# Output product of a trunk layer: two weight chunks in one product of 512 columns, and the norms' steps between half units

## The chip, the cores and the metric

The kernel runs on one core of a Trainium2 chip. The metric is the device time of one execution in microseconds (us), the median of several executions. The engines are named as in the profile: PE is TensorE (PEld its weight loads), DVE VectorE, ACT ScalarE, POOL GpSimd, SP SyncE, which here only issues transfers.

## The reference, cut to what matters

One trunk layer over 640 tokens (512 of a prompt, 8 streams of 16), model width 1024. Three recurrent branches are merged, the merged rows are multiplied by `w_out`, normed, added to the input, normed again and fed to a SwiGLU channel mixer:

```
merged = g0 * (y_a @ w_br_ssd) + g1 * (y_b @ w_br_gla) + g2 * (y_c @ w_br_ml)
mix = merged @ w_out                                    # (640, 1024) @ (1024, 1024)
x = x + g1 * rmsnorm(mix, g_post_mix)
h = rmsnorm(x, g_pre_ffn) * (1 + sc2) + sh2
f = (silu(h @ w_ffn_gate) * (h @ w_ffn_up)) @ w_ffn_down
y = x + g2 * rmsnorm(f, g_post_ffn)
```

The change is in the product with `w_out` and in the place of the two norms behind it. All is in float32; the kernel splits each operand into a high and a low part in a rounded 32-bit form and makes three products (high with low, low with high, high with high), which one PSUM bank sums.

## The kernel before, in words

**Projection** runs all large products in one sequence of units. A unit is one PSUM bank: for the output product one token tile of 128 rows by 256 output columns, which is 8 slices of the inner dimension by 3 products, 24 matmuls (lines 459, 460, 461). The stationary operand is the activation (`pj_act_hi`, `pj_act_lo`), the moving one the weight chunk of 256 columns. Units alternate between two banks, and the unit two places later needs the eviction of this one. Chunks 0 and 1 of `w_out` lie in the two ordinary weight slots (`pj_hi`, `pj_lo`), chunks 2 and 3 in a third and fourth slot, which are parts of a tile of the merge stage (`mg_yt_hi`, `mg_yt_lo`). A chunk is loaded by SP, its high part is made by ACT in two halves (line 370), its low part by DVE (line 379); these are the *splits*. The output product has 20 units, tile by tile, in each tile the four chunks: tile 0 is units 0 to 3, tile 4 units 16 to 19. Behind it comes the channel mixer's first product, units of 24 matmuls of 320 columns (lines 452 to 454), on chunks *up 0*, *up 1* and *up 2*.

**Norm** takes each tile's evictions (`take`, line 2798, ACT) into `no_mix`, of which there are two buffers, and then goes through four steps per tile:

- *root*: ACT sums the squares (line 2804), POOL makes the inverse root (2828, 2830);
- *sum*: DVE scales by root and gate and adds the input (2843, 2847), ACT sums the squares again (2808), POOL makes the root again;
- *scale*: DVE writes the normed rows `no_h` (2852);
- *turn*: PE transposes them (2881, eight transposes), DVE scales and shifts (2861, 2864), ACT and DVE split the result into the high and low activation of the channel mixer (2813, 2869).

**The order** is a list (`plan`, in `layer`), made by hand, of units and steps; each engine runs through it in that order and waits on semaphores where it needs another. A step behind unit u so stands behind unit u's own eviction on ACT, and in front of the next unit on PE. Before the change step k of tile t stands behind unit 3 + 4t + k of the output product, and those of tile 4 behind its last unit and the first three of the channel mixer:

```
v = u - u_out - 3
plan += [(norm, s) for k, s in enumerate(norm.STEPS) if v == 4 * (k // 4) + k % 4]
```

The splits of a chunk stand with the first unit after the last use of its slot (`self.splits` in `tabulate`), in front of that unit's eviction on ACT and DVE.

Of the kernel before, what the change touches and what calls it, by code (L numbers as in the profile page):

```python
# [219 lines left out]
class Chunk:  # L220


    def __init__(self, kind, how, pieces, dst=0, units=None):
        self.kind, self.how, self.pieces, self.dst = kind, how, pieces, dst
        self.n_units = units or (4 if kind == "CM" else NT)


class Projection:
# [29 lines left out]

    def tabulate(self):
# [23 lines left out]
        for n, c in enumerate(self.chunks):  # L283
# [139 lines left out]
    def multiply(self, pe, u):  # L423
# [4 lines left out]
        if c.how == "wino":  # L428
            pe.wait_ge(self.lo_done, self.index[n, x] + 1)
        elif u == self.first[n]:  # L430
            pe.wait_ge(self.lo_done, self.index[n, self.last_job[n]] + 1)
        if self.rank[u]:
            pe.wait_ge(self.read[self.bank[u]], self.rank[u])
# [21 lines left out]
        else:  # L455
            tok = slice(x * P, (x + 1) * P)
            out = self.out(u)[:, 0:CW]
            for k in range(KT):
                nc.tensor.matmul(out, ahi[:, k, tok], lo[:, k], start=(k == 0), stop=False)  # L459
                nc.tensor.matmul(out, alo[:, k, tok], hi[:, k], start=False, stop=False)  # L460
                last = nc.tensor.matmul(out, ahi[:, k, tok], hi[:, k], start=False, stop=(k == KT - 1))  # L461
        last.then_inc(self.acc_full, 1)

    def ring_free(self, eng, u):
        r = self.ring[u]
        stored = self.cm_stored if self.how(u) in self.CM else self.tm_stored
        if r >= self.RING:
            eng.wait_ge(stored[r % self.RING], 16 * (r // self.RING))
# [5 lines left out]
    def act_unit(self, act, u):  # L474
# [4 lines left out]
        for k, q in self.splits[u]:  # L479
            self.split_hi(act, k, q)  # L480
        if u >= 1:
            self.act_late(act, u - 1)
        if u >= 2:
            self.act_store(act, u - 2)
            if self.units[u - 2][1] == 6 and self.how(u - 2) == "wino":
                self.ffn.split_hi(act, 2 * self.chunks[self.units[u - 2][0]].dst + 1, self.units[u - 2][0], 2)
# [11 lines left out]
        elif c.how in ("copy_tm", "silu_tm"):  # L498
            out = self.tm_out[:, self.ring[u] % self.RING, :]
            act.wait_ge(self.acc_full, u + 1)  # L500
            self.ring_free(act, u)
            if c.how == "copy_tm":
                nc.scalar.activation(out, acc[:, 0:CW], ACT.Copy).then_inc(read, 1)
            else:
                nc.scalar.activation(out, acc[:, 0:CW], ACT.Tanh, scale=0.5).then_inc(self.tanh_done, 1)
# [7 lines left out]
        elif c.how == "out":  # L513
            act.wait_ge(self.acc_full, u + 1)
            self.norm.take(act, x, c.dst, acc[:, 0:CW], read)
# [6 lines left out]
    def act_late(self, act, u):  # L522
        how = self.how(u)
        if how == "bias_tm":
            out = self.tm_out[:, self.ring[u] % self.RING, :]
# [10 lines left out]
    def act_store(self, act, u):  # L536
# [8 lines left out]
        elif c.how in self.TM:  # L545
# [3 lines left out]
            act.dma_start(self.pm[x * P:(x + 1) * P, c.dst:c.dst + CW], self.tm_out[:, r % self.RING, :]  # L549
                          ).then_inc(self.tm_stored[r % self.RING], 16)  # L550

    def dve_unit(self, dve, u):
# [3 lines left out]
        for k, q in self.splits[u]:  # L556
            self.split_lo(dve, k, q)
        acc, read = self.out(u), self.opening_read if u in self.OPENING else self.read[self.bank[u]]
        if c.how == "silu_tm":
            out = self.tm_out[:, self.ring[u] % self.RING, :]  # L560
            dve.wait_ge(self.tanh_done, self.nth[u] + 1)
            nc.vector.scalar_tensor_tensor(out, out, 1.0, acc[:, 0:CW], ALU.add, ALU.mult).then_inc(read, 1)
        elif c.how == "bias_tm":
            out = self.tm_out[:, self.ring[u] % self.RING, :]
# [4 lines left out]
            at = c.dst - S_MO  # L569
            nc.vector.tensor_tensor(out, acc[:, 0:CW], self.mo_bias[:, at:at + CW], ALU.add).then_inc(read, 1)  # L570
# [2164 lines left out]
class Norm(Stage):  # L2735
# [57 lines left out]
    def take(self, act, t, c, acc, read):  # L2793
# [4 lines left out]
        self.nc.scalar.activation(self.mix[:, t % 2, c:c + CW], acc, ACT.Copy).then_inc(read, 1)  # L2798
# [420 lines left out]
def spread(plan, stage, steps, units, apart=None):  # L3219

    done = 0
    for n, u in enumerate(units):
        plan.append((None, u))
# [9 lines left out]
def lead(plan, stage, units):  # L3233

    for n, u in enumerate(units):
        plan.append((None, u))
# [4 lines left out]
def layer(nc, products, consts, masks, act_hi, act_lo, proj, a, outs, c_t, mod, scratch, shared, x_rows, y_rows):  # L3241
# [8 lines left out]
    u_gr, u_mq = u_gv + 20, first("copy_cm", 4)  # L3250
# [10 lines left out]
    with ExitStack() as keep:  # L3261
# [17 lines left out]
        with ExitStack() as own:  # L3279
            ssd = Ssd(nc, area(own, "ss_", early, ("st_out",)), consts, masks, mx, par, (x_tm, b_tm, bc_cm), small_tm, pm,  # L3280
                      (a["ssd_dt_bias"][0], a["ssd_a_log"][0], a["ssd_d"][0]), a["state_ssd"][0], outs[3][0, 0],
                      outs[9][0], ys[0], landed(("tm",), u_z + 20, "z"))
    with ExitStack() as own:
        gla = Gla(nc, area(own, "gl_", second, ("s_out0", "s_out1", "s_out2", "s_out3")), consts, mx, small_cm, pt, pm, a["gla_w_gate"][0], a["gla_b_gate"][0],
                  a["state_gla"][0], outs[4][0, 0], outs[10][0], ys[1], landed(("tm", "cm"), u_gv + 20, "gv"),
                  landed(("tm",), u_gr + 20, "gr"))
    with ExitStack() as own:
        mlstm = Mlstm(nc, area(own, "ml_", late, ("pc_out", "c_out0", "c_out1", "c_out2")), consts, masks, mx, small_tm, pt, pm, a["ml_b_i"][0], a["ml_b_f"][0],
                      a["state_mlstm_c"][0], a["state_mlstm_n"][0], a["state_mlstm_m"][0], [o[0, 0] for o in outs[5:8]],
                      [o[0] for o in outs[11:14]], ys[2], landed(("tm", "cm"), u_mv + 20, "mv"),  # L3290
                      landed(("tm",), u_mo + 20, "mo"))
# [27 lines left out]
    for k, s in enumerate(rest):  # L3319
        plan += [(None, u_z + k), (conv, s)]  # L3320
    plan.append((small, small.STEPS[0]))
    u_ssd = u_z + len(rest)
    split = ssd.STEPS.index(("b", 0, 0)) + 1
    spread(plan, ssd, ssd.STEPS[:split], range(u_ssd, u_qk + 2))
    spread(plan, ssd, ssd.STEPS[split:], range(u_qk + 2, u_gr - 1))
    lead(plan, gla, range(u_gr - 1, u_gr + 4))
    spread(plan, gla, gla.STEPS, range(u_gr + 4, u_mo - 1))
    split = mlstm.STEPS.index(("head", 0, 3)) + 1
    lead(plan, mlstm, range(u_mo - 1, u_mo + 4))
    spread(plan, mlstm, mlstm.STEPS[:split], range(u_mo + 4, u_br + 2))  # L3330
# [244 lines left out]
```

## Time and profile before

| | |
|---|---|
| median of 3 executions | 1734.71 us (1734.28 to 1734.72) |
| the profiled execution | 1736.12 us, its span 1734.3 us |
| PE busy | 1688.9 us, 97% of the span |
| DVE, ACT, POOL busy | 1015.5, 645.2, 86.1 us |
| granted TensorE clock, mean | 0.995 |
| output product, first matmul to the first of the channel mixer | 1226.87 to 1290.19 us |

The profile counts an engine as busy while an instruction of it runs. Matmuls overlap, so the time that a matmul costs is the distance from its start to the start of the next one, not its duration. Times in the timeline are from the span's start.

### The profile page before, as it was taken

How to read it: one execution, taken by the hardware profiler on the slowest of the kernel's cores; microseconds unless marked ns; L12 is line 12 of the kernel's file. 1: busy time of each engine (PE TensorE's matmuls, PEld its weight loads, DVE VectorE, ACT ScalarE, POOL GpSimd, SP SyncE). 2: the span in 40 equal slices, each digit the busy share in tenths (PEclk: the TensorE clock that was granted, in tenths of full speed). 3: DMA queues.
4: the chain of work that ended last, by engine and by line, in shares of the span. 5: the costliest groups of instructions: out<-in, count | busy, mean ns of one | idle time of the engine just before them, and what ended most of it. 6: DMA issues, size and time to landing. Idle time of an engine off the chain costs nothing.

```text
span 1734.3 us, 30744 instructions
## 1 busy us (share of the span) xinstructions
PE 1688.9 (97%) x12016; PEld 1582.0 (91%) x12016; DVE 1015.5 (59%) x1878; ACT 645.2 (37%) x1336; POOL 86.1 (5%) x160
## 2 busy tenths in 40 slices
PE   6999999999999999999999999999999999999997
PEld 4889998888999998999998899999999999999996
DVE  3745356644655554434543434555667788878886
ACT  4423334333433332233433343322343343343342
POOL 0000000000222220000000000000010000000001
PEclk8999999999999999999999999999999999999999
DMA  9862323575534346844456756445341223233224
GB/s 342 300 227 87 119 90 101 173 213 171 177 130 132 107 133 213 251 145 151 144 163 206 258 169 227 153 154 167 90 134 50 73 75 97 74 97 91 80 74 158
DMA packets 242080, 259.91 MB, mean 150 GB/s; under 512 B 15271, under 2 KB 221031, under 8 KB 239888
## 3 DMA queue, kind: packets, MB, share of 16 engines
q1 hardware_dynamic: 213550, 228.88, 41.5%
q10 hardware_dynamic: 28386, 29.06, 4.9%
q8 instruction: 96, 1.57, 0.4%
q14 instruction: 48, 0.39, 0.1%
HBM read 196.73 MB, written 61.17 MB: 149 GB/s over the span
## 4 chain that ended last, share of the span: by engine, by line
PE 57%; issue 29%; PEld 3%; DVE 3%; DMA 3%; SPq 1%; DVEq 1%; ACT 1%; POOLq 0%; POOL 0%; ACTq 0%; PEldq 0%
PE pj_acc L452 10%; PE pj_acc L454 9%; PE pj_acc L453 9%; PE pj_acc L459 5%; PE pj_acc L460 5%; PE pj_acc L461 5%; PE mx L1895 2%; PEld pj_acc L454 1%; PEld pj_acc L452 1%; PEld pj_acc L453 1%; DMA pj_raw<-in_w_in 1%; PE mx L2429 1%; PE mx L2383 1%; DMA hd_w<-in_w_ada 1%; PE mx L2374 1%
## 5 line engine op out<-in xcount | busy, mean ns | idle before, releaser
L452 PE MATMUL pj_acc<-pj_act_hi,pj_lo 128*128 128x320 f32 x1176 | 378.6, 322 | 2.2 <-DVE pj_lo L379 1.0
L454 PE MATMUL pj_acc<-pj_act_hi,pj_hi 128*128 128x320 f32 x1176 | 363.3, 309 | 0.0
L453 PE MATMUL pj_acc<-pj_act_lo,pj_hi 128*128 128x320 f32 x1176 | 363.1, 309 | 0.0
L459 PE MATMUL pj_acc<-pj_lo,pj_act_hi 128*128 128x256 f32 x880 | 254.7, 289 | 1.2 <-DVE pj_lo L379 0.7
L460 PE MATMUL pj_acc<-pj_hi,pj_act_lo 128*128 128x256 f32 x880 | 248.8, 283 | 0.0
L461 PE MATMUL pj_acc<-pj_hi,pj_act_hi 128*128 128x256 f32 x880 | 248.8, 283 | 0.0
L452 PEld LDWEIGHTS pj_acc<-pj_act_hi,pj_lo 128*128 128x128 f32 x1176 | 220.9, 188 | 23.5 <-issue 19.9
L453 PEld LDWEIGHTS pj_acc<-pj_act_lo,pj_hi 128*128 128x128 f32 x1176 | 221.1, 188 | 3.8 <-issue 3.3
L454 PEld LDWEIGHTS pj_acc<-pj_act_hi,pj_hi 128*128 128x128 f32 x1176 | 220.7, 188 | 0.0
L379 DVE TENSOR_TENSOR pj_lo<-pj_raw,pj_hi 128x1024 fp32r<-128x1024 f32 (+1 forms) x136 | 165.5, 1220 | 75.9 <-ACT pj_hi L370 72.4
L459 PEld LDWEIGHTS pj_acc<-pj_lo,pj_act_hi 128*128 128x128 f32 x880 | 168.4, 191 | 11.5 <-issue 10.4
L460 PEld LDWEIGHTS pj_acc<-pj_hi,pj_act_lo 128*128 128x128 f32 x880 | 168.5, 192 | 0.6 <-issue 0.5
L461 PEld LDWEIGHTS pj_acc<-pj_hi,pj_act_hi 128*128 128x128 f32 x880 | 168.4, 191 | 0.0
L370 ACT ACTIVATE pj_hi<-pj_raw 128x1024 fp32r<-128x1024 f32 (+1 forms) x136 | 141.6, 1051 | 41.2 <-PE pj_acc L454 30.4
L406 ACT ACTIVATE pj_hi<-pj_raw 128x512 fp32r<-128x512 f32 (+1 forms) x136 | 92.2, 698 | 152.3 <-PE mx L3085 81.3
L413 DVE TENSOR_TENSOR pj_lo<-pj_raw,pj_hi 128x512 fp32r<-128x512 f32 (+1 forms) x136 | 103.5, 774 | 17.5 <-ACT pj_hi L406 13.3
L3018 PE MATMUL mx<-ff_t_hi,pj_lo 128*128 128x320 f32 x304 | 94.0, 309 | 0.3 <-issue 0.3
L3020 PE MATMUL mx<-ff_t_hi,pj_hi 128*128 128x320 f32 x304 | 93.9, 309 | 0.0
L3019 PE MATMUL mx<-ff_t_lo,pj_hi 128*128 128x320 f32 x304 | 93.9, 309 | 0.0
L452 PE MATMUL pj_acc<-mg_yt_hi,pj_lo 128*128 128x320 f32 x256 | 79.7, 311 | 1.0 <-DVE mg_yt_lo L2684 1.0
L454 PE MATMUL pj_acc<-mg_yt_hi,pj_hi 128*128 128x320 f32 x256 | 79.1, 309 | 0.0
L453 PE MATMUL pj_acc<-mg_yt_lo,pj_hi 128*128 128x320 f32 x256 | 79.1, 309 | 0.0
(431 smaller groups left out, 3128.1 us busy)
## 6 DMA issues: line engine op xcount, KB each, us to landing
pj_raw<-in_w_in SPq DMA_DIRECT2D x50, 1024.0 KB, 5.6
ar_w<-in_w_ada SPq DMA_DIRECT2D x16, 1024.0 KB, 7.4
pm<-pj_tm_out ACTq DMA_DIRECT2D x100, 128.0 KB, 2.6
pj_raw<-in_w_ffn_gate SPq DMA_DIRECT2D x22, 512.0 KB, 4.0
pj_raw<-in_w_ffn_up SPq DMA_DIRECT2D x22, 512.0 KB, 5.3
pj_raw<-in_w_ffn_down SPq DMA_DIRECT2D x11, 1024.0 KB, 5.0
hd_w<-in_w_ada SPq DMA_DIRECT2D x16, 512.0 KB, 11.8
pt<-pj_cm_out ACTq DMA_DIRECT2D x48, 160.0 KB, 2.1
```

Of the source, the lines that this page charges most:

```text
L370: self.nc.scalar.activation(hi[:, k, 0:w], raw[:, k, 0:w], ACT.Copy).then_inc(self.hi_done, 1)
L379: self.nc.vector.tensor_tensor(lo[:, k, 0:w], raw[:, k, 0:w], hi[:, k, 0:w].bitcast(F32), ALU.subtract).then_inc(self.lo_done, 1)
L413: self.nc.vector.tensor_tensor(self.block(self.lo, n, q), self.block_source(n, q), self.block(self.hi, n, q).bitcast(F32), ALU.subtract).t ...
L452: nc.tensor.matmul(out, lo[:, k, col], ahi[:, k, tok], start=(k == 0), stop=False)
L453: nc.tensor.matmul(out, hi[:, k, col], alo[:, k, tok], start=False, stop=False)
L454: last = nc.tensor.matmul(out, hi[:, k, col], ahi[:, k, tok], start=False, stop=(k == KT - 1))
L459: nc.tensor.matmul(out, ahi[:, k, tok], lo[:, k], start=(k == 0), stop=False)
L460: nc.tensor.matmul(out, alo[:, k, tok], hi[:, k], start=False, stop=False)
L461: last = nc.tensor.matmul(out, ahi[:, k, tok], hi[:, k], start=False, stop=(k == KT - 1))
L3018: nc.tensor.matmul(out, wlo[:, k], ahi[:, k], start=(k == 0), stop=False)
L3019: nc.tensor.matmul(out, whi[:, k], alo[:, k], start=False, stop=False)
L3020: last = nc.tensor.matmul(out, whi[:, k], ahi[:, k], start=False, stop=(k == 3))
```

## The change

It does four things.

- Chunks of `w_out` get a *mate*, and the list of chunks now begins 1, 0, 2, 3, so that column chunk 0 lies in slot 0 and chunk 1 in slot 1. A unit whose chunk has a mate is *wide*: 512 columns, one bank, 24 matmuls (lines 492 to 494 of the new kernel), and one eviction of 512 columns. Chunks 1 and 0 stay apart for token tiles 0 and 1 and are wide for tiles 2 to 4; chunks 2 and 3 are wide for all five tiles.
- The units of the output product are now 12: 0 and 1 (chunk 1, tiles 0 and 1), 2 and 3 (chunk 0, tiles 0 and 1), 4 and 5 (chunks 2 and 3 together, tiles 0 and 1), then two wide units for each of tiles 2, 3 and 4.
- A wide unit has two places in the plan, its first four slices and its last four (*half a* and *half b*), and steps can stand between them on PE. ACT and DVE do the splits at half a and the eviction at half b. Counting places, v = 0 to 3 are the four narrow units and v = 4 to 19 the halves of the eight wide ones; the steps of tile t begin behind place 5, 8, 11, 15 and 19.
- The first unit of a token-major chunk waits for the chunk's first half in front of slice 0 and for the second in front of slice 4, not for both in front of slice 0.

```diff
-    def __init__(self, kind, how, pieces, dst=0, units=None):
+    def __init__(self, kind, how, pieces, dst=0, units=None, mate=None):
...
+    def wide(self, u):
+        n, x = self.units[u]
+        return self.chunks[n].mate is not None and (x >= 2 or n != self.first_of("out"))
+    def part(self, stage, u):
+        return (1 if stage else 0) if self.wide(u) else None
+    def span(self, u):
+        c = self.chunks[self.units[u][0]]
+        return (min(c.dst, self.chunks[c.mate].dst), 2 * CW) if self.wide(u) else (c.dst, CW)
...
-                self.splits[u_out + 1] += [(n, 0), (n, 1)]
+                self.splits[u_out + 1 + far] += [(n, 0), (n, 1)]
...
+    def weights_in(self, pe, u, k):
+        n = self.units[u][0]
+        own = self.chunks[n].mate if self.wide(u) else n
+        if u == self.first[own] and k % 4 == 0:
+            pe.wait_ge(self.lo_done, self.index[own, k // 4] + 1)
...
-        elif u == self.first[n]:
+        elif u == self.first[n] and c.kind == "CM":
             pe.wait_ge(self.lo_done, self.index[n, self.last_job[n]] + 1)
-        if self.rank[u]:
+        if self.rank[u] and part != 1:
             pe.wait_ge(self.read[self.bank[u]], self.rank[u])
...
-            out = self.out(u)[:, 0:CW]
-            for k in range(KT):
+            out = self.out(u)[:, 0:self.span(u)[1]]
+            if self.wide(u) and self.slot[n] < 2:
+                hi, lo = (w[:].rearrange("p s k c -> p k s c") for w in (self.hi, self.lo))
+                out = out.rearrange("p (s c) -> p s c", s=2)
+            elif self.wide(u):
+                hi, lo = (w[:, :, 0:2 * CW] for w in self.merge.yt[0])
+            for k in range(KT) if part is None else range(4 * part, 4 * part + 4):
+                self.weights_in(pe, u, k)
...
-        self.nc.scalar.activation(self.mix[:, t % 2, c:c + CW], acc, ACT.Copy).then_inc(read, 1)
+        self.nc.scalar.activation(self.mix[:, t % 2, span[0]:span[0] + span[1]], acc[:, 0:span[1]], ACT.Copy
+                                  ).then_inc(read, 1)
...
-    for u in range(u_out, len(proj.units)):
-        plan.append((None, u))
-        v = u - u_out - 3
-        plan += [(norm, s) for k, s in enumerate(norm.STEPS) if v == 4 * (k // 4) + k % 4]
+    for v, slot in enumerate(slots(u_out, len(proj.units))):
+        plan.append(slot)
+        part, u = slot
+        plan += [(norm, s) for k, s in enumerate(norm.STEPS) if v == (5, 8, 11, 15, 19)[k // 4] + k % 4]
...
-    chunks += [Chunk("TM", "out", [(0, CW, cols(a["w_out"][0], n * CW))], n * CW) for n in range(4)]
+    for n, c in enumerate((1, 0, 2, 3)):
+        chunks.append(Chunk("TM", "out", [(0, CW, cols(a["w_out"][0], c * CW))], c * CW,
+                            mate=len(chunks) + 1 if n % 2 == 0 else None))
...
-    order += [(base - 4 + c, t) for t in range(NT) for c in range(4)]
+    order += [(base - 4 + c, t) for c in range(3) for t in range(2)]
+    order += [(base - 4 + c, t) for t in range(2, NT) for c in (0, 2)]
```

How this moves instructions shows at three places. Each row is a place in the engine's order, the line, the operation, what is written from what, and the shape. First ACT in the middle of the output product, before the change: four evictions (2798) to a tile, the root's squares (2804) one eviction behind the turn's two copies (2813).

```order
848 L2798 ACTIVATE no_mix<-pj_acc 128x256 x2
849 L2813 ACTIVATE pj_act_hi<-no_yf 128x4x128 x2
850 L2798 ACTIVATE no_mix<-pj_acc 128x256
851 L2804 ACTIVATE no_junk,no_stat<-no_mix 128x1024
852 L2798 ACTIVATE no_mix<-pj_acc 128x256
853 L2808 ACTIVATE no_junk,no_stat<-no_mix 128x1024
```

And ACT after it, from the root of tile 0 to the turn of tile 2 (evictions are now line 2842, squares 2849 and 2853, the turn's copies 2858).

```order
849 L2849 ACTIVATE no_junk,no_stat<-no_mix 128x1024
850 L2853 ACTIVATE no_junk,no_stat<-no_mix 128x1024
851 L2842 ACTIVATE no_mix<-pj_acc 128x512
852 L2858 ACTIVATE pj_act_hi<-no_yf 128x4x128 x2
853 L2849 ACTIVATE no_junk,no_stat<-no_mix 128x1024
854 L2842 ACTIVATE no_mix<-pj_acc 128x512
855 L2853 ACTIVATE no_junk,no_stat<-no_mix 128x1024
856 L2842 ACTIVATE no_mix<-pj_acc 128x512
857 L2858 ACTIVATE pj_act_hi<-no_yf 128x4x128 x2
858 L2849 ACTIVATE no_junk,no_stat<-no_mix 128x1024
859 L2853 ACTIVATE no_junk,no_stat<-no_mix 128x1024
860 L2842 ACTIVATE no_mix<-pj_acc 128x512
861 L2858 ACTIVATE pj_act_hi<-no_yf 128x4x128 x2
```

The root of tiles 1 and 2 now stands directly behind the turn of the tile before, although that tile's last eviction (851, 856) is already ahead of the turn. Second, ACT at the end of the output product after the change: three splits of *up 0* and *up 1* (387) now stand together, between the eviction in front of the last and the turn of tile 3; before they stood apart, one and then two, with an eviction between.

```order
864 L2853 ACTIVATE no_junk,no_stat<-no_mix 128x1024
865 L2842 ACTIVATE no_mix<-pj_acc 128x512
866 L387 ACTIVATE pj_hi<-pj_raw 128x1024 x3
867 L2858 ACTIVATE pj_act_hi<-no_yf 128x4x128 x2
868 L2842 ACTIVATE no_mix<-pj_acc 128x512
869 L2849 ACTIVATE no_junk,no_stat<-no_mix 128x1024
```

Third, PE at the first turn after the change: it stands inside a wide unit of tile 2, between two products of the same bank; before it stood between units of 256 columns.

```order
7026 L493 MATMUL pj_acc<-pj_hi,pj_act_lo 128x512
7027 L494 MATMUL pj_acc<-pj_hi,pj_act_hi 128x512
7028 L2926 MATMUL mx<-table,no_h 128x128 x8
7029 L492 MATMUL pj_acc<-pj_lo,pj_act_hi 128x512
7030 L493 MATMUL pj_acc<-pj_hi,pj_act_lo 128x512
```

## Rows read from the trace of the kernel before

**Rows 1.** The page: each engine's busy time; line 459 (busy, mean ns, idle before).

```profile
PE 1688.9 (97%) x12016; PEld 1582.0 (91%) x12016; DVE 1015.5 (59%) x1878; ACT 645.2 (37%) x1336; POOL 86.1 (5%) x160
...
L459 PE MATMUL pj_acc<-pj_lo,pj_act_hi 128*128 128x256 f32 x880 | 254.7, 289 | 1.2 <-DVE pj_lo L379 0.7
```

**Rows 2.** Windows: us, busy (x) of PE, PEld, DVE, ACT, POOL, clock, DMA share, GB/s.

```profile
1226.87:1290.19 63.32, 61.37 (x514) 60.70 (x513) 40.46 (x47) 28.86 (x52) 6.05 (x17) 1.00 0.32 98
1290.19:1321.59 31.40, 29.87 (x203) 28.92 (x201) 23.27 (x28) 16.68 (x24) 1.49 (x4) 1.00 0.23 73
```

**Rows 3.** What PE waited for, 1226 to 1323 us: total, times, longest.

```profile
PE mx L2881 <- DVE no_h L2852: 1.5, 2, 1.2
```

**Rows 4.** PE timeline: start us, us; first and last of 96 matmuls, and the turns.

```profile
1248.82 0.37 PE L459 MATMUL pj_acc<-mg_yt_lo,pj_act_hi 128*128 128x256 f32 x1
...
1260.21 0.28 PE L461 MATMUL pj_acc<-mg_yt_hi,pj_act_hi 128*128 128x256 f32 x1
1260.34 1.09 PE L2881 MATMUL mx<-table,no_h 128*128 128x128 f32 x8
1261.19 0.36 PE L459 MATMUL pj_acc<-mg_yt_lo,pj_act_hi 128*128 128x256 f32 x1
...
1272.71 1.10 PE L2881 MATMUL mx<-table,no_h 128*128 128x128 f32 x8
```

**Rows 5.** PE timeline, channel mixer: first and last of 60 matmuls of 512 columns.

```profile
1412.97 0.40 PE L3083 MATMUL mx<-pj_lo,ff_f 128*128 128x512 f32 x1
...
1426.35 0.39 PE L3085 MATMUL pj_acc<-pj_hi,ff_f 128*128 128x512 f32 x1
```

**Rows 6.** Timeline around PE's first wait of the output product.

```profile
1229.62 0.28 PE L461 MATMUL pj_acc<-pj_hi,pj_act_hi 128*128 128x256 f32 x1
1229.94 0.38 ACT L2798 ACTIVATE no_mix<-pj_acc 128x256 f32<-128x256 f32 x1 [0.44 <-PE pj_acc L461]
1230.64 0.39 PE L459 MATMUL pj_acc<-pj_lo,pj_act_hi 128*128 128x256 f32 x1 [0.73 <-DVE pj_lo L379]
```

**Rows 7.** Timeline of tile 1's norm and of its turn, on ACT and DVE.

```profile
1252.55 1.06 ACT L2804 ACTIVATE no_junk<-no_mix 128x1024 f32<-128x1024 f32 x1
1254.73 1.28 DVE L2843 SCALAR_TENSOR_TENSOR no_mix<-no_mix,no_stat,no_gate 128x1024 f32<-128x1024 f32 x1 [1.82 <-POOL no_stat L2830]
1259.53 0.75 DVE L2852 TENSOR_SCALAR no_h<-no_mix,no_stat 128x1024 f32<-128x1024 f32 x1 [2.22 <-POOL no_stat L2830]
1263.93 0.63 ACT L2813 ACTIVATE pj_act_hi<-no_yf 128x512 fp32r<-128x512 f32 x1 [0.75 <-DVE no_yf L2864]
1264.47 0.36 ACT L2798 ACTIVATE no_mix<-pj_acc 128x256 f32<-128x256 f32 x1
```

**Rows 8.** Groups by line: ACT's copy of 512 columns out of PSUM, the nearest in kind.

```profile
L2137 ACT ACTIVATE ml_ct_b<-mx 128x512 f32<-128x512 f32 x32 | 17.5, 602 | 6.8 <-PE mx L2429 6.4
```

**Rows 9.** DVE timeline at the end of the output product.

```profile
1285.64 0.75 DVE L2852 TENSOR_SCALAR no_h<-no_mix,no_stat 128x1024 f32<-128x1024 f32 x1
1286.30 2.35 DVE L379 TENSOR_TENSOR pj_lo<-pj_raw,pj_hi 128x1024 fp32r<-128x1024 f32 x2
```

**Rows 10.** PE timeline, the turn of tile 3, and the channel mixer's wait.

```profile
1286.44 1.09 PE L2881 MATMUL mx<-table,no_h 128*128 128x128 f32 x8 [1.22 <-DVE no_h L2852]
...
1321.59 0.41 PE L452 MATMUL pj_acc<-pj_act_hi,pj_lo 128*128 128x320 f32 x1 [0.99 <-DVE pj_lo L379]
```

**Rows 11.** Windows of PE alone: us, busy (x), granted clock, DMA share, GB/s.

```profile
24.00:26.00 2.00, 1.07 (x16) 1.00 1.06 387
26.00:28.00 2.00, 0.00 (x0) 0.93 1.04 388
...
36.00:38.00 2.00, 1.94 (x7) 0.51 1.07 366
```

**Rows 12.** Windows at the kernel's end, columns as in rows 2.

```profile
1722.00:1724.00 2.00, 0.56 (x3) 0.14 (x1) 1.85 (x3) 1.34 (x4) 1.63 (x4) 1.00 0.00 0
1726.00:1728.00 2.00, 0.00 (x0) 0.00 (x0) 1.86 (x4) 0.00 (x0) 0.00 (x0) 0.89 0.70 262
```

More of the change, by code:

```diff
@@ L478, in act_unit @@
         c = self.chunks[n]
[L479 to L486, printed above, removed]
+        if part != 1:
+            for k, q in self.splits[u]:
+                self.split_hi(act, k, q)
+            if u >= 1:
+                self.act_late(act, u - 1)
+            if u >= 2:
+                self.act_store(act, u - 2)
+                if self.units[u - 2][1] == 6 and self.how(u - 2) == "wino":
+                    self.ffn.split_hi(act, 2 * self.chunks[self.units[u - 2][0]].dst + 1, self.units[u - 2][0], 2)
+        if part == 0:
+            return
         acc, read = self.out(u), self.opening_read if u in self.OPENING else self.read[self.bank[u]]
@@ L514, in act_unit @@
             act.wait_ge(self.acc_full, u + 1)
-            self.norm.take(act, x, c.dst, acc[:, 0:CW], read)
+            self.norm.take(act, x, self.span(u), acc, read)
         elif c.how == "wino":
@@ L605, in landed @@
             stored, hows = (self.tm_stored, self.TM) if kind == "tm" else (self.cm_stored, self.CM)
-            total = sum(self.how(u) in hows for u in range(last))
-            for r in range(self.RING):
+            total, size = sum(self.how(u) in hows for u in range(last)), len(stored)
+            for r in range(size):
                 if total > r:
-                    eng.wait_ge(stored[r], 16 * ((total - r + self.RING - 1) // self.RING))
+                    eng.wait_ge(stored[r], 16 * ((total - r + size - 1) // size))
     def sp_unit(self, sp, u):
@@ L3221, in spread @@
     done = 0
-    for n, u in enumerate(units):
-        plan.append((None, u))
+    for n, unit in enumerate(units):
+        plan.append(unit)
         upto = (n + 1) * len(steps) // len(units)
@@ L3233, in lead @@
 def lead(plan, stage, units):
-    for n, u in enumerate(units):
-        plan.append((None, u))
+    for n, unit in enumerate(units):
+        plan.append(unit)
         if n == len(units) - 3:
@@ L3318, in layer, with slots @@
     rest = conv.STEPS[n_conv:]
-    for k, s in enumerate(rest):
-        plan += [(None, u_z + k), (conv, s)]
+    def slots(start, stop):
+        return [(part, u) for u in range(start, stop) for part in ((None, "rest") if proj.wide(u) else (None,))]
+    opened = slots(u_z, u_qk + 2)
+    for s in rest:
+        plan += [opened.pop(0), (conv, s)]
     plan.append((small, small.STEPS[0]))
-    u_ssd = u_z + len(rest)
     split = ssd.STEPS.index(("b", 0, 0)) + 1
-    spread(plan, ssd, ssd.STEPS[:split], range(u_ssd, u_qk + 2))
@@ L3345, in layer @@
         plan += [(ffn, s) for s in ffn.STEPS if (v == (10, 15, 17, 18, 19)[s[1]] if s[0] == "last" else u == at[s[0]] + ((3, 4, 6, 8, 9)[s[1]] if s[0] == "turned" else 0))]
[L3346 removed]
+    assert [(s, u) for s, u in plan if s in (None, "rest")] == slots(0, len(proj.units))
     for stage in (conv, ada, small, ssd, gla, mlstm, merge, norm, ffn):
```

112 lines of the change are left out of this document (62 added, 50 removed).

## The prediction

> **What bounds the kernel now.** I read the engines' busy times first: PE is busy 97% of the span, no other engine above 59% [rows 1]. So a change pays by what it takes from PE's own work or from its waits, and costs by the waits that it makes. The windows then give the stretch that is touched: the output product takes 63.3 us, of which PE stands still for 2.0, and the first 31.4 us of the channel mixer hold another 1.5 [rows 2]. The list of waits names them: 1.5 us in front of the transposes, for the normed rows of line 2852, for the turns of tiles 3 and 4 [rows 3], and 0.7 for a chunk's low part, in the output product [rows 1, 6]; and 1.0 in the channel mixer, again for a low part [rows 10].
>
> What a matmul costs is seen only from start to start. 96 matmuls of 256 columns start between 1248.82 and 1260.21, 0.120 us apart [rows 4]. 60 matmuls of 512 columns, with the same roles of stationary and moving operand, start between 1412.97 and 1426.35, 0.227 us apart [rows 5]. Neither is a new kind.
>
> What decides, I think, is the timeline of one tile's norm [rows 7]. Tile 1's root begins on ACT at 1252.55; the normed rows are written from 1259.53 for 0.75 us; the transposes start at 1260.34 [rows 4]. This **chain** is 7.8 us long and goes ACT, POOL, DVE, ACT, POOL, DVE, PE, each waiting for the one before (POOL ends DVE's 1.82 and 2.22 us of idle time). From the first transpose to the point at which ACT is free of the turn's two copies it is 4.1 us (1260.34 to 1264.47) [rows 4, 7]. Before the change the turns of tiles 1 and 2 are 12.37 us apart on PE (1260.34, 1272.71) [rows 4], the work of four units and eight transposes. Turn plus chain are 4.2 + 7.8 = 12.0 us (0.1 for the drain ahead of the root). So the chain just fits under PE's work, with 0.4 us to spare.
>
> **The matmuls.** The output product had 20 x 24 = 480 matmuls at 0.120, 57.6 us. It has 96 at 0.120 and 192 at 0.227, 11.5 + 43.6 = 55.1. That is **-2.5 us**, 13 ns for each pair joined. The Trainium skill ("TensorE: Matmul & The Clock Gate", section "Back-to-back issue gap") gives an isolated gap of columns over 2.4 GHz plus about 2.5 ns, which by an estimate from it makes 109 and 216 ns, so joining would save 2.6 ns a pair, 0.5 us in all, and the sum would be up to 2.0 us higher. The rows show 120 ns where it says 109, so the measurement decides.
>
> **The opening.** PE's second unit waited for chunk 1's neighbour: from the last start of unit 0 at 1229.62 to 1230.64, 0.9 us beyond the usual step (the 0.73 of idle time, and what the last matmul's duration of 0.28 covers of it) [rows 6]. In the new order unit 1 uses the same chunk as unit 0, and the next chunk is needed at 1232.6, its second half at 1234.1. Both low halves were there at 1230.6 [rows 6]; the second now stands behind an eviction on ACT, and I put it at about 1232.6. Chunks 2 and 3 are due at 1238.4 and four high halves behind each other, at 0.97 to 1.05 us each, with DVE behind them, end about 1237. That is **-1.0 us**, between -1.1 and 0. The waits for half a chunk that the earlier token-major products get can only save, and hardly that: the first products of all token-major units together show 1.2 us of idle time in the whole kernel, 0.7 of it the wait above [rows 1].
>
> **Tile 3's old wait.** PE stood idle for 1.2 us, 1.4 with what the last matmul's duration covers as above, because DVE wrote the normed rows only at 1285.64, behind a split of *up 0* [rows 9, 10]. The splits now come behind line 2852. **-1.4 us**.
>
> **The new turns.** Here I set PE's work between two turns against turn plus chain. A half unit is 12 x 0.227 = 2.72 us. The eviction of 512 columns is taken at 0.60 us, from ACT's copy of the same size out of PSUM [rows 8]; 0.38 for 256 columns [rows 6] and 0.76 for two of them are the bounds. It starts 0.2 us after the matmul's step has ended (1229.62 + 0.12 to 1229.94) [rows 6].
>
> - Tile 0: its last eviction follows place 5, which ends at 1226.87 + 11.5 + 5.4 = 1243.8. Eviction, drain and chain give 1243.8 + 0.2 + 0.6 + 0.1 + 7.8 = 1252.5. PE reaches the turn three halves later, at 1252.0. Wait 0.5.
> - Tile 1: its eviction is long done, but on ACT its root stands behind tile 0's two copies. Turn to turn is 12.0 us. PE has the transposes, 0.85 us [rows 4], and three halves, 8.2: 9.0. Wait **3.0**.
> - Tile 2: the same three halves, the same 12.0. Wait **3.0**.
> - Tile 3: four halves, 0.85 + 10.9 = 11.7; its last eviction also stands between turn and root, so 12.0 + 0.6 = 12.6. Wait 0.9.
>
> Together **+7.4 us**. At the end of the output product that is -2.5 - 1.0 - 1.4 + 7.4 = +2.5: the channel mixer starts at 1292.7 instead of 1290.2.
>
> **Behind it.** ACT now has three splits of *up 0* and *up 1* between eviction and turn of tile 3. DVE does three low halves behind line 2852, some 1.14 us apart [rows 9], about 1289.0 to 1292.5, and only then the turn's steps, although PE's transposes are over at 1290. ACT's second copy so ends near 1296, tile 4's last eviction 0.6 later; the second unit of the channel mixer wants that bank at 1296.2 and waits 0.4. Tile 4's chain, with the split of *up 1* ahead of it on DVE, ends near 1305.5, and PE, three units of 3.5 us on, waits some 2 us there and in front of the third unit together, where before it was 0.3 beyond the usual. **+1.8 us**, between 1.0 and 2.5. SP is passed by one transfer: the load for the channel mixer's last product now stands behind tile 4's store, some 6 us later, and is wanted tens of us after; nothing. From 1321.6 on PE's time is its own work (its wait there stays), so the shift lasts to the end.
>
> The sum is 2.5 + 1.8 = **+4.3 us** on the profiled span of 1734.3 us. That execution took 1736.1 us, 1.4 above the median; the difference goes onto the median of 1734.7: **1739.0 us**. A pace of 0.213 or 0.240 us instead of 0.227 would move this by only 0.3 either way, since from turn 0 to turn 3 the chain sets the pace and a faster matmul only waits longer.
>
> **The rivals.**
>
> 1. *The chain stays hidden* (the other side). Turn 1 and 2 would find their rows ready, if ACT's root did not start behind the copies or the chain were shorter than in rows 7. All turn waits gone, the sum is -2.5 - 1.0 - 1.4 = -4.9: 1729.8 us. It decides at turn to turn: at 9.0 us on PE there is no wait, and up to 4.9 us of waits in all the change still gains. Against it speak the order on ACT and that no step of the chain is shortened. 0.06.
> 2. *The channel mixer takes the lateness up.* Its first 31 us are paced by DVE and ACT in turn, as PE's wait of 1.0 for *up 2* shows [rows 10]. If these are ahead when PE comes late, 1.0 to 1.8 us go: 1737.2 to 1738.0 us. For: this wait exists. Against: tile 4's steps, which lie ahead of that split on DVE, are late as well. 0.19.
> 3. *The clock falls in a wait of 3 us.* After PE had stopped from 25.2 to 28.4 the granted clock was 0.93 of full in the window at 26 to 28 and 0.50 (the level of 1.2 GHz) until the window at 36 to 38, some 10.2 us [rows 11]. That would cost 5.1 us, less the next turn's wait which it swallows (3.0 or 0.9): 1741.1 to 1743.2 us. Against it: PE had been half idle before that stop, while at the kernel's end, after dense work, the last matmul runs at 1722.2 and the window at 1726 to 1728 still has 0.89 [rows 12]. 0.10. The same page of the Trainium skill (section "Why this matters for your kernels") warns of idle gaps between bursts of matmuls as what lowers the clock; by that rule this case would be the likeliest, and I keep it at a tenth because of rows 12.
>
> **How the numbers follow.** The forecast has 0.65, with 3.2 to 5.3 us of loss by its bounds (1737.9 to 1740.0). About 0.2% of the time, 3.5 us, is what a measurement can tell; a twentieth of the forecast's 0.65 lies below it. Slower by over 0.2%: 0.60 + 0.10 + a little of rival 2, 0.74. Within: 0.20. Faster: 0.06. The range must reach to rival 2 and into rival 3: 1737.0 to 1742.0 us; rival 1 and the dear half of rival 3 are left out.
>
> **What would show it.** In the changed kernel's waits, line 2926 on DVE's line 2897 with some 8 us in total, two of them near 3.0. Matmuls of 512 columns 0.227 us apart; no wait in the first four units; first turn near 1252.5, the next two 12.0 us apart; the channel mixer's first matmul near 1292.7; the granted clock 1.00 in all of it. The prediction is wrong if the turns are 9 to 10 us apart (then rival 1), if the mixer's third and fourth unit follow without a gap (rival 2), or if a window near 1263 or 1275 shows half the clock (rival 3).

## The result and the profile after

The changed kernel takes 1740.49 us in the median of 7 executions (1737.75 to 1740.78), the kernel before 1734.13 us in 7 (1733.26 to 1734.72): a ratio of 1.0033, 95% interval 1.0024 to 1.0042. By this ratio the loss is 5.7 us; the two medians are 6.4 us apart, the two means 5.6. 4.3 us were forecast, and 1740.5 lies in the range. The profiled execution took 1737.75 us, the least of the seven.

Two stretches hold the loss. The windows of the changed kernel, from the output product's first matmul to the channel mixer's first, and from there to the mixer's wait for *up 2* (us, then busy time of PE, PEld, DVE, ACT, POOL, granted clock, DMA share, GB/s), answer to [rows 2]:

```profile
1223.61:1290.02 66.41, 62.00 (x323) 51.91 (x321) 39.43 (x45) 27.64 (x43) 6.06 (x17) 0.97 0.30 88
1290.02:1323.19 33.17, 30.32 (x201) 28.91 (x200) 24.29 (x30) 17.13 (x24) 1.49 (x4) 1.00 0.26 80
```

The output product went from 63.32 to 66.41 us, +3.1 (forecast +2.5), the mixer's first part from 31.40 to 33.17, +1.8 (forecast +1.8). Behind them the span is 412.8 us in this trace and 412.7 in that of before. The two stretches together are 4.9 us longer in this trace, and 6.2 us in the second trace of the changed kernel (below); the loss of 5.7 us lies between. The span as a whole is only 1.7 us longer here because this execution came to the output product 3.3 us earlier; that is chance, as a second trace of the kernel before shows below. So from here on I compare these two stretches, which repeat to 0.01 us in the kernel before (in the changed one they differ with the clock, see below), and use the ratios for the verdicts.

PE's waits in the stretch, and the five turns with PE's idle time ahead of each, answer to [rows 3, 4, 10]:

```profile
PE mx L2926 <- DVE no_h L2897: 5.6, 5, 2.7
PE pj_acc L477 <- DVE pj_lo L396: 1.0, 1, 1.0
PE pj_acc L477 <- issue: 0.7, 2, 0.4
```

```profile
1249.44 1.09 PE L2926 MATMUL mx<-table,no_h 128*128 128x128 f32 x8 [0.18 <-DVE no_h L2897]
...
1261.55 1.52 PE L2926 MATMUL mx<-table,no_h 128*128 128x128 f32 x8 [2.66 <-DVE no_h L2897]
...
1273.67 1.10 PE L2926 MATMUL mx<-table,no_h 128*128 128x128 f32 x8 [1.13 <-DVE no_h L2897]
...
1286.28 1.09 PE L2926 MATMUL mx<-table,no_h 128*128 128x128 f32 x8 [0.43 <-DVE no_h L2897]
...
1302.79 1.09 PE L2926 MATMUL mx<-table,no_h 128*128 128x128 f32 x8 [1.18 <-DVE no_h L2897]
```

The turns of tiles 0, 1 and 2 are 12.11 and 12.12 us apart, that of tile 3 follows 12.61 later: 12.0, 12.0 and 12.6 were worked out. Why the wait at tile 2 is 1.13 and not 2.7 shows in the granted clock (windows of 1 us, columns as above):

```profile
1261.00:1262.00 1.00, 0.45 (x4) 0.45 (x5) 0.49 (x1) 0.00 (x0) 0.00 (x0) 1.00 0.91 299
1262.00:1263.00 1.00, 1.00 (x7) 1.00 (x6) 0.69 (x1) 0.00 (x0) 0.00 (x0) 0.53 1.01 414
1263.00:1264.00 1.00, 1.00 (x4) 0.81 (x3) 0.96 (x2) 0.23 (x1) 0.00 (x0) 0.50 0.24 90
1264.00:1265.00 1.00, 1.00 (x3) 0.72 (x3) 0.91 (x2) 0.40 (x1) 0.00 (x0) 0.50 0.00 0
1265.00:1266.00 1.00, 1.00 (x5) 0.81 (x4) 0.90 (x3) 0.76 (x2) 0.00 (x0) 0.76 0.00 0
```

Behind the wait of 2.66 us the clock fell to half (1.2 GHz) for some 3.4 us. PE's work there took longer, and the wait at tile 2's turn was shorter by as much: the turns did not move.

The chain of tile 1 on ACT and DVE shows what set them, and answers to [rows 7]:

```profile
1251.65 0.63 ACT L2858 ACTIVATE pj_act_hi<-no_yf 128x512 fp32r<-128x512 f32 x1 [3.35 <-DVE no_yf L2909]
...
1253.03 0.63 ACT L2858 ACTIVATE pj_act_hi<-no_yf 128x512 fp32r<-128x512 f32 x1 [0.75 <-DVE no_yf L2909]
1253.75 1.06 ACT L2849 ACTIVATE no_junk<-no_mix 128x1024 f32<-128x1024 f32 x1
...
1255.94 1.29 DVE L2888 SCALAR_TENSOR_TENSOR no_mix<-no_mix,no_stat,no_gate 128x1024 f32<-128x1024 f32 x1 [1.54 <-POOL no_stat L2875]
...
1260.74 0.75 DVE L2897 TENSOR_SCALAR no_h<-no_mix,no_stat 128x1024 f32<-128x1024 f32 x1 [2.22 <-POOL no_stat L2875]
```

Tile 0's turn starts at 1249.44, ACT is done with its second copy and starts tile 1's root at 1253.75, 4.3 us on; the transposes start 7.8 us after that. ACT stood idle for 3.35 us ahead of the first copy, with tile 1's last eviction already made and its root waiting in line behind the turn.

### The profile page after: what moved, and what is told of

It reads as the page before. It is cut to its first block, busy times and chain, and to the rows that moved or that the text cites. A ratio compares the mean times of both kernels' runs of the same rounds, so it can differ in the third digit from the quotient of the medians.

```text
span 1736.0 us, 30335 instructions
## 1 busy us (share of the span) xinstructions
PE 1688.4 (97%) x11824; PEld 1572.5 (91%) x11824; DVE 1015.9 (59%) x1878; ACT 644.8 (37%) x1328; POOL 86.2 (5%) x160
## 4 chain that ended last, share of the span: by engine, by line
PE 57%; issue 30%; PEld 3%; DVE 3%; DMA 2%; SPq 1%; ACT 1%; DVEq 1%; POOLq 0%; POOL 0%; ACTq 0%; PEldq 0%
PE pj_acc L477 10%; PE pj_acc L479 9%; PE pj_acc L478 9%; PE pj_acc L492 5%; PE pj_acc L493 5%; PE pj_acc L494 5%; PE mx L1939 2%; PEld pj_acc L479 1%; PEld pj_acc L477 1%; PEld pj_acc L478 1%; DMA pj_raw<-in_w_in 1%; PE mx L2427 1%; PE mx L2418 1%; PE mx L2473 1%; DMA hd_w<-in_w_ada 1%
## 5 line engine op out<-in xcount | busy, mean ns | idle before, releaser
L492 PE MATMUL pj_acc<-pj_lo,pj_act_hi 128*128 128x256 f32 (+1 forms) x856 | 251.1, 293 | 0.5
L493 PE MATMUL pj_acc<-pj_hi,pj_act_lo 128*128 128x256 f32 (+1 forms) x856 | 245.1, 286 | 0.0
L494 PE MATMUL pj_acc<-pj_hi,pj_act_hi 128*128 128x256 f32 (+1 forms) x856 | 245.0, 286 | 0.0
L492 PEld LDWEIGHTS pj_acc<-pj_lo,pj_act_hi 128*128 128x128 f32 x856 | 164.3, 192 | 11.6 <-issue 10.4
L493 PEld LDWEIGHTS pj_acc<-pj_hi,pj_act_lo 128*128 128x128 f32 x856 | 164.2, 192 | 1.6 <-issue 0.5
L494 PEld LDWEIGHTS pj_acc<-pj_hi,pj_act_hi 128*128 128x128 f32 x856 | 164.1, 192 | 1.1
```

## The experiments

### The changed kernel and the kernel before, once more

No edit.

> The changed kernel once more, beside the others on the same chip. The chain theory (the norm's chain of 7.8 us and ACT's 4.2 us of turn set turns 1 and 2, 12.0 us apart) expects 4.3 to 6 us over the kernel before, with waits of about 3 us at the turn of tile 1 and 1 to 3 us at that of tile 2. The clock theory (half the clock after the wait of 3 us is a part of the loss) expects a window at half the clock right behind tile 1's turn in this profile again, and a spread of some 3 us over the executions.

> The kernel before, profiled once more. It settles what in the two traces is the change and what differs from execution to execution ahead of the output product: in its first trace PE waits 1.3 us for a state's load near 385 us, in those of the changed kernels not. If that wait belongs to the order of instructions it is here again; if it is chance it may be gone, and the product's start moves by as much. The stretch of the output product must be 63.3 us again, the channel mixer's first part 31.4 us.

The changed kernel took 1739.95 us in 5 executions, a ratio of 1.0035 (1.0023 to 1.0048) to the kernel before. In its trace the clock fell again, but behind the wait of tile 2. The turns of tiles 1, 2 and 3, a window behind the first of them and two at the fall:

```profile
1263.08 1.09 PE L2926 MATMUL mx<-table,no_h 128*128 128x128 f32 x8 [2.66 <-DVE no_h L2897]
...
1275.18 1.94 PE L2926 MATMUL mx<-table,no_h 128*128 128x128 f32 x8 [2.71 <-DVE no_h L2897]
...
1289.20 1.10 PE L2926 MATMUL mx<-table,no_h 128*128 128x128 f32 x8 [0.26 <-DVE no_h L2897]
```

```profile
1264.00:1265.00 1.00, 1.00 (x7) 0.82 (x6) 0.91 (x2) 0.00 (x0) 0.00 (x0) 1.00 0.67 266
...
1275.00:1276.00 1.00, 0.82 (x4) 0.82 (x5) 0.12 (x1) 0.00 (x0) 0.00 (x0) 0.62 0.90 348
1276.00:1277.00 1.00, 1.00 (x7) 1.00 (x6) 0.69 (x1) 0.00 (x0) 0.00 (x0) 0.50 0.69 283
```

Here it cost: the turns of tiles 2 and 3 are 14.02 us apart and not 12.61, since only a short wait was there to take it up, and the two stretches together are 100.95 us, against 99.58 in the first trace. The expectation that the fall would be behind tile 1's turn again was a miss: the wait there is 2.66 us, as in the first trace, and the clock stayed at 1.00 behind it. So the length of the wait alone does not decide, and which of the two waits the fall follows differs from execution to execution. The expected spread of some 3 us was another miss; these five executions lie within 1.5 us (1739.16 to 1740.68), the first seven within 3.0.

The kernel before took 1734.23 us in 11 executions (ratio 1.0002, 0.9993 to 1.0011). Its second trace has the stretches of the first to 0.01 us, but begins the output product at 1223.84 and not 1226.87:

```profile
1223.84:1287.16 63.32, 61.36 (x515) 60.69 (x513) 40.47 (x47) 28.86 (x52) 6.05 (x17) 1.00 0.33 98
1287.16:1318.56 31.40, 29.87 (x203) 28.91 (x201) 23.27 (x28) 16.68 (x24) 1.49 (x4) 1.00 0.23 73
```

The wait of 1.3 us near 385 us was absent in it. The 3.3 us ahead of the output product are therefore put down to the execution and not to the change.

### The root ahead of the turn

```diff
-    STEPS = [(k, t) for t in range(NT) for k in ("root", "sum", "scale", "turn")]
+    STEPS = [("root", 0), ("sum", 0), ("scale", 0), ("root", 1), ("turn", 0),
+             ("sum", 1), ("scale", 1), ("root", 2), ("turn", 1), ("sum", 2),
...
+    PLACES = (5, 6, 7, 8, 8, 9, 10, 11, 11, 12, 13, 14, 15, 16, 17, 18, 19, 20, 21, 22)
...
-        plan += [(norm, s) for k, s in enumerate(norm.STEPS) if v == (5, 8, 11, 15, 19)[k // 4] + k % 4]
+        plan += [(norm, s) for k, s in enumerate(norm.STEPS) if v == norm.PLACES[k]]
```

> Only the root of tiles 1 and 2 is moved, on all engines, from behind the turn of the tile before to just ahead of it. Chain theory: ACT's 4.2 us of turn no longer stand ahead of the root, but DVE's do, to 5.0 us behind the turn's first transpose, and from there the chain is 5.6 us: turns 10.6 us apart instead of 12.0, with 9.0 us of work between, so waits of 1.4 us instead of 3.0, twice. That is 3.3 us less than the changed kernel, about 1.0 to 2.5 us over the kernel before. Rival, that the turns wait for something else than ACT's order (the evictions, POOL, the x1 store): the waits stay at 3 us and the time that of the changed kernel.

1735.73 us in 11 executions, ratio 1.0012 (1.0003 to 1.0021): 4.2 us less than the changed kernel in the same session. The turns of tiles 1 and 2:

```profile
1260.53 1.09 PE L2930 MATMUL mx<-table,no_h 128*128 128x128 f32 x8 [1.03 <-DVE no_h L2901]
...
1270.99 1.09 PE L2930 MATMUL mx<-table,no_h 128*128 128x128 f32 x8 [1.11 <-DVE no_h L2901]
```

They are 10.46 us apart (10.6 expected), with waits of 1.0 and 1.1 us (1.4 expected). The two stretches are 63.05 + 33.17 = 96.22 us, 3.4 under the first trace of the changed kernel (3.3 expected). With waits of 1.1 us the clock stayed at 1.00. Only ACT's order changes by this edit: PE and DVE have no work in a root, and POOL takes its steps in the same sequence as before. That one step's place, with no instruction added or taken away, makes up most of the loss: ACT's order was the cause.

### A shorter chain

```diff
-            act.wait_ge(E("x1"), t + 1)
-            nc.scalar.activation(self.junk[:], self.mix[:, t % 2], ACT.Square, accum_out=self.stat[:, t, 3:4])
-            act.drain().then_inc(E("squared"), 1)
...
-        if kind in ("root", "sum"):
+        if kind == "root":
...
-            dve.wait_ge(E("root"), 2 * t + 2)
+            dve.drain()
...
-            nc.vector.tensor_scalar(self.h[:], self.mix[:, t % 2], self.stat[:, t, 5:6], None, ALU.mult).then_inc(E("h"), 1)
+            nc.vector.tensor_scalar(self.h[:], self.mix[:, t % 2], self.stat[:, t, 2:3], None, ALU.mult).then_inc(E("h"), 1)
```

> The changed kernel without the second norm's root: ACT's second sum of squares and POOL's second root are left out, and the normed rows are scaled with the first root, so the output is another one. Chain theory: the chain loses 2.2 us, turn to turn is 9.9 us, the waits at the turns of tiles 1 and 2 fall from 3.0 to 0.9, those of tiles 0, 3 and 4 go, and the time is some 8 us under the changed kernel, about 1732 us. Rival, that evictions of 512 columns, the pace of the matmuls or the transposes inside a unit cost the time: no more than 2 us under the changed kernel.

1731.00 us in 11 executions, ratio 0.9981 (0.9972 to 0.9989), 9 us under the changed kernel's 1739.95 (8 expected). The two stretches take 61.06 + 30.91 = 91.97 us, 7.6 under the first trace of the changed kernel. The turns are 9.98 us apart (9.9 expected), with waits of 0.5 and 0.6:

```profile
1259.99 1.09 PE L2924 MATMUL mx<-table,no_h 128*128 128x128 f32 x8 [0.52 <-DVE no_h L2895]
...
1269.97 1.09 PE L2924 MATMUL mx<-table,no_h 128*128 128x128 f32 x8 [0.59 <-DVE no_h L2895]
```

Wide units, their evictions and the transposes inside them are all still there, so none of these was the cost.

### PE's own pace

Each product of 512 columns is issued as two of 256, once in the changed kernel and once in the version with the steps put anew (below).

```diff
-                nc.tensor.matmul(out, ahi[:, k, tok], lo[:, k], start=(k == 0), stop=False)
...
+                for c2 in range(2 if self.wide(u) else 1):
...
+                    nc.tensor.matmul(o, ahi[:, k, tok], l, start=(k == 0 and c2 == 0), stop=False)
+                    nc.tensor.matmul(o, alo[:, k, tok], h, start=False, stop=False)
+                    last = nc.tensor.matmul(o, ahi[:, k, tok], h, start=False,
+                                            stop=(k == KT - 1 and (c2 == 1 or not self.wide(u))))
```

> The changed kernel with each product of 512 columns issued as two of 256 into the halves of the same bank; units, halves, steps and evictions stay. Chain theory: the matmuls take 2.5 us more (0.240 instead of 0.227 us a pair, 192 pairs), but from turn 0 to turn 3 only the waits shrink, so the time rises by 0.3 us, up to 1. Rival, that PE's own pace sets the time also here: it rises by 2.5 us.

> The version with the norm's steps put anew, with each product of 512 columns issued as two of 256 into the halves of the same bank. Here no turn waits, so PE's own pace should set the time. Chain theory: now the joining shows, 2.5 us more by the forecast's pace (0.227 us), 1.7 us by the pace that the changed kernel's trace shows (0.231), so output product and channel mixer's first part take 1.7 to 2.5 us more than with joined products. Rival, that joining is worth nothing or costs: the same or less.

In the changed kernel it costs nothing: 1739.53 us in 6 executions (ratio 1.0031, 1.0019 to 1.0042) against 1739.95, and the output product takes exactly as long as in the first trace of the changed kernel. The clock fell in both traces behind the turn of tile 1, here behind a wait of 2.50 us, so they can be compared. The two stretches, then that turn and a window behind it:

```profile
1225.36:1291.77 66.41, 62.83 (x514) 62.03 (x513) 39.46 (x45) 27.61 (x43) 6.05 (x17) 0.97 0.30 89
1291.77:1324.90 33.13, 30.29 (x202) 28.91 (x200) 24.25 (x30) 17.11 (x24) 1.49 (x4) 1.00 0.26 78
```

```profile
1263.30 1.09 PE L2935 MATMUL mx<-table,no_h 128*128 128x128 f32 x8 [2.50 <-DVE no_h L2906]
```

```profile
1265.00:1266.00 1.00, 1.00 (x7) 1.00 (x6) 1.00 (x2) 0.50 (x1) 0.00 (x0) 0.50 0.02 8
```

192 more matmuls went into the waits: PE's idle time at the turns of tiles 0 to 3 falls from 4.4 to 3.5 us (the expected 0.3 us more was still too much). In the version without those waits they show: 1732.13 us in 11 executions (ratio 0.9987, 0.9978 to 0.9995) against 1730.79, and 59.64 + 32.92 = 92.56 us for the stretches against 91.50, 0.8 us of the difference in the output product and 0.3 behind it. So joining is worth **1.1 us** here and not the 1.7 or 2.5 us expected.

Where it is worth something shows in the paces of these two versions. First the steps put anew with joined products: 48 matmuls on the chunks in the merge stage's tile, then 24 on the chunks in the ordinary slots (the first of each, and the last).

```profile
1236.21 0.39 PE L492 MATMUL pj_acc<-mg_yt_lo,pj_act_hi 128*128 128x512 f32 x1
...
1247.44 0.39 PE L492 MATMUL pj_acc<-pj_lo,pj_act_hi 128*128 128x512 f32 x1
...
1252.67 0.40 PE L494 MATMUL pj_acc<-pj_hi,pj_act_hi 128*128 128x512 f32 x1
```

Then the same with narrow products, 96 and 48 matmuls.

```profile
1236.70 0.28 PE L500 MATMUL pj_acc<-mg_yt_lo,pj_act_hi 128*128 128x256 f32 x1
...
1247.96 0.28 PE L500 MATMUL pj_acc<-pj_lo,pj_act_hi 128*128 128x256 f32 x1
...
1253.60 0.28 PE L502 MATMUL pj_acc<-pj_hi,pj_act_hi 128*128 128x256 f32 x1
```

On the ordinary slots 512 columns take 0.227 us, as in the channel mixer [rows 5], and two of 256 take 0.240, so a joined pair saves 13 ns, as forecast. On the merge stage's tile 512 columns take 0.234 us and two of 256 take 0.235, so it saves 1 ns at most. Only 72 of the 192 pairs lie in the ordinary slots (the wide units of tiles 2 to 4 on chunks 0 and 1): 0.9 us from them and 0.1 from the other 120 make up the measured 1.1.

### The clock

```diff
+FILL = 12
...
+        if t in (1, 2):
+            hi, w = self.proj.acts(self.proj.chunks[0])[0], self.proj.merge.yt[0][0]
+            for k in range(FILL):
+                nc.tensor.matmul(self.mx[:, 4], hi[:, k % KT, 4 * P:5 * P], w[:, k % KT, 0:2 * CW],
+                                 start=(k == 0), stop=(k == FILL - 1))
         pe.wait_ge(E("h"), t + 1)
```

> Twelve matmuls of 512 columns whose result nobody reads are put in front of the turns of tiles 1 and 2, 2.7 us of PE's wait of 3.0 us. Chain theory: they fill idle time, turns stay 12.0 us apart, and the granted clock stays at 1.00 in the output product; the time is the changed kernel's or up to 1 us less, since the next turn's wait had swallowed most of what half the clock cost. Clock theory: the half clock is what costs, and the time falls by 2 us or more. If neither holds and the waits are shorter than thought, the time rises by up to 5 us.

1739.10 us in 6 executions, ratio 1.0029 (1.0018 to 1.0041), 0.9 under the changed kernel in the same session, with intervals that overlap. The turns are where they were (12.07 us apart), no wait is left at those of tiles 1 and 2, and the clock is 1.00 throughout:

```profile
1224.96:1291.30 66.34, 65.74 (x346) 55.14 (x345) 39.43 (x45) 27.61 (x43) 6.02 (x17) 1.00 0.30 89
1291.30:1324.47 33.17, 30.33 (x201) 28.90 (x200) 24.30 (x30) 17.12 (x24) 1.48 (x4) 1.00 0.26 79
```

So the clock fell only where the waits were left open, and that added 0 to 1.4 us to an execution; the other 4.8 us stand without it (99.51 against 94.72 us for the stretches).

### The opening

The kernel before, with the waits for half a chunk alone.

```diff
+    def weights_in(self, pe, u, k):
...
+        n = self.units[u][0]
+        if u == self.first[n] and k % 4 == 0:
+            pe.wait_ge(self.lo_done, self.index[n, k // 4] + 1)
...
-        elif u == self.first[n]:
+        elif u == self.first[n] and c.kind == "CM":
...
             for k in range(KT):
+                self.weights_in(pe, u, k)
```

> The kernel before with only one part of the change: the first unit of a token-major chunk waits for the chunk's first half ahead of slice 0 and for the second ahead of slice 4. All theories: 0 to 0.7 us less than the kernel before, since the wait at 1230.6 is the only one of its kind. If it gained 1 us or more, a part of the change's gain would lie outside the output product.

1733.63 us in 11 executions, ratio 0.9997 (0.9988 to 1.0006): nothing that the time can tell. In the trace the output product is 0.99 us shorter and the mixer's first part the same. That is more than the 0.7 us expected, which counted only the idle time of 0.73 us and not what the last matmul's duration covers of the wait; all of it lies in the output product. These waits alone already give all that the opening has to give:

```profile
1226.38:1288.71 62.33, 61.13 (x515) 60.73 (x513) 40.48 (x47) 28.87 (x52) 6.06 (x17) 1.00 0.33 100
```

### The steps put anew

```diff
-    STEPS = [(k, t) for t in range(NT) for k in ("root", "sum", "scale", "turn")]
+    STEPS = [("root", 0), ("sum", 0), ("scale", 0), ("root", 1), ("sum", 1),
+             ("turn", 0), ("scale", 1), ("root", 2), ("sum", 2), ("turn", 1),
+             ("scale", 2), ("root", 3), ("turn", 2), ("sum", 3), ("scale", 3),
+             ("root", 4), ("sum", 4), ("turn", 3), ("scale", 4), ("turn", 4)]
+    PLACES = (5, 7, 7, 8, 8, 9, 10, 11, 13, 13, 13, 15, 15, 17, 19, 19, 20, 20, 21, 22)
```

> The same wide units, with the norm's steps put anew: root and sum of a tile ahead of the turn of the tile before, turns behind places 9, 13, 15, 20 and 22. Chain theory: no turn of tiles 0 to 3 waits, that of tile 4 some 0.6 us; 4.5 us less than the kernel before, 1729.6 us, with the matmuls' 2.5 us, the opening's 1.0 and tile 3's old wait of 1.4 kept. Rival, that wide units as such cost (a slower pace, later evictions): no better than the kernel before.

> The version with the norm's steps put anew once more, beside the one with narrow products: output product and channel mixer's first part 91.5 us as in its first trace, the time 2.5 to 3.5 us under the kernel before.

1731.16 us in 11 executions, ratio 0.9982 (0.9973 to 0.9991), and again 1730.79 in 11, ratio 0.9983 (0.9974 to 0.9992). It beats both kernels: 3.1 us under the kernel before, 9 us under the changed one. Its waits, and its stretches in the second trace:

```profile
PE pj_acc L477 <- DVE pj_lo L396: 1.0, 1, 1.0
PE mx L2930 <- DVE no_h L2901: 0.5, 1, 0.5
PE pj_acc L477 <- issue: 0.3, 1, 0.3
```

```profile
1224.70:1283.56 58.86, 58.73 (x315) 49.92 (x313) 36.91 (x43) 27.59 (x44) 6.30 (x17) 1.00 0.33 98
1283.56:1316.20 32.64, 30.84 (x209) 29.89 (x209) 26.36 (x32) 17.11 (x24) 1.48 (x4) 1.00 0.27 82
```

4.5 us under the kernel before were expected; it is 3.2 by the stretches. The missing 1.3 us is about what the matmuls' term fell short by (2.5 us expected, 1.1 measured). (The output product alone is 4.5 us shorter and the mixer's first part 1.2 longer, since the turn of tile 3, with 0.85 us of transposes, now stands in the mixer.)

## Why the prediction was right, and by how much

It was right in the sign, in the place and in the cause; its size, 4.3 us, was short by 1.4 us of the 5.7 measured (by 2.1 of the 6.4 between the medians). Term by term, in the output product:

| term | forecast | measured | by |
|---|---|---|---|
| matmuls joined | -2.5 | -1.1 | narrow products with and without waits |
| opening | -1.0 | -1.0 | the half-chunk waits alone |
| tile 3's old wait | -1.4 | -1.4 | gone, from the trace |
| turns of tiles 0, 1, 2, 3 | +7.4 | +6.5 | below |
| output product, clock at 1.00 | +2.5 | +3.0 | the version with the waits filled |
| channel mixer's first part | +1.8 | +1.8 | the trace |
| half the clock | not in the sum | 0 to +1.4 | two traces of the changed kernel, one of the filled |

- **The turn waits** cost 6.5 us and not 7.4; that is what the stretch of 66.34 us (clock at 1.00) leaves when the other three terms are taken off. Read from the turns, start to start and beyond the usual step of 0.23, it is 0.3 + 2.8 + 2.9 + 0.6 = 6.6 us for tiles 0 to 3 (tile 2 from the second trace, the others from the first), against 0.5 + 3.0 + 3.0 + 0.9. The turns themselves came 12.1 us apart, as the sum of turn and chain said: neither ACT's 4.3 us nor the chain's 7.8 us depends on how long PE works between them. PE's work between them was longer than forecast, so what was left as waits was shorter.
- **The matmuls' term was mis-sized.** I took the pace of 512 columns from the channel mixer, 0.227 us, whose weights lie in the ordinary slots, and gave it to all 192 matmuls. 120 of them have their weights in the merge stage's tile, where the pace is 0.234 us. Rows 4 mix the two places as well: in the trace of before 24 matmuls of 256 columns on the merge stage's tile (1257.51 to 1260.21) start 0.117 us apart, 48 on the ordinary slots (1251.75 to 1257.39) 0.120. The weight of the term was judged rightly: a slower pace only shortens the waits, which the narrow products in the changed kernel showed outright.
- **The rule on the back-to-back gap**, which the Trainium skill gives in "TensorE: Matmul & The Clock Gate", section "Back-to-back issue gap", was set aside for the rows. By an estimate from it joining would have given 0.5 us. Measured are 1.1 us, nearer to that than to my 2.5, but by chance: the saving is 13 ns a pair in one place and at most 1 ns in the other, where the rule makes 2.6 ns in both, and neither of its two gaps is the one measured (109 and 216 ns against 117 to 120 and 227 to 234).
- **Rival 3, the clock, came true in part**, beside the forecast and not in its place. The prediction named half the clock near 1263 or 1275 as a sign that it is wrong, and expected a clock of 1.00 throughout; the sign appeared in both traces of the changed kernel. I gave it one tenth, with half the clock for 10.2 us and a price of 2.1 to 4.2 us. In both traces the clock fell behind a wait of 2.7 us, but for some 3.4 us, at a price of 0 or 1.4 us. The step that failed was to set rows 12 against it: that the clock held for 5 us after the last matmul did not mean that it would hold behind a wait in dense work. The same page of the Trainium skill, section "Why this matters for your kernels", warns of idle gaps between bursts of matmuls. The traces agree in three of the four waits of 2.5 to 2.7 us; behind the fourth, of 2.66 us, the clock held.
- **The channel mixer's first part** has the forecast sum, not quite the forecast parts: beyond the kernel before, start to start, it is 0.1 us at the second unit (0.4 forecast), 0.6 at the third and 0.9 at tile 4's turn. No experiment took these apart.
- **Rival 2** fell: the mixer took nothing up, its first part is 1.8 us longer in all traces of the changed kernel. **Rival 1** fell as soon as the turns were 12.1 us apart; its condition, root ahead of turn and no waits, is what the steps put anew make true, and they gain. Its 1729.8 us was too low: it left out what the mixer still loses and had the matmuls' term of 2.5 us; 1730.8 and 1731.2 us were measured.

What is left open: why 512 columns run slower from the merge stage's tile than from the ordinary slots, while 256 columns run a little faster, was not tried. Nor was what decides whether the clock falls behind a wait of 2.7 us.

## What to carry to other kernels

When steps of a side chain are placed between units of the busiest engine, add up the chain's own round (here turn plus chain, 12.0 us on ACT, POOL and DVE) and compare it with the work between two of its steps; if the round is longer, a faster product only waits longer, and the place of one waiting instruction in an in-order queue decides. Put what is ready (the next tile's sum of squares) ahead of what waits for the busy engine (the turn's copies). And take the pace of an instruction from the same place and the same operands' tile as where it is going to run, if there is one.

## What the runs showed of the hardware that was not expected

- The granted clock fell to half behind three of four waits of PE in dense work (2.50, 2.66 and 2.71 us), each time for some 3.4 us. Behind the fourth, 2.66 us at the same turn of the same kernel, it stayed at 1.00, and behind waits of 1.1 us it never fell. Filling the waits with matmuls that nobody reads kept it at 1.00, at no cost.
- The pace of a matmul differed with the tile that its weights lie in: 512 columns took 0.227 us from the ordinary slots and 0.234 from the merge stage's tile, 256 columns 0.120 and 0.117. Joining two of 256 was worth 13 ns in the one and at most 1 in the other.
- Issuing 192 products of 512 columns as 384 of 256 cost nothing in one version and 1.1 us in another of the same program, on the engine that is busy for 97% of the span.
- Two executions of one kernel reach the same point of the program, at 1227 us, up to 3.0 us apart, while the 95 us behind it repeat to 0.01 us. A change of a few us in one stage is read from that stage's windows, not from two spans.
